# The order of work where the memory projections end, and the place of a tangent's first use

**Profiler page.** One profiled execution on the slowest core, in us unless ns is written; L12 is line 12 of the kernel. 1 busy time (PEld: TensorE's weight loads), 2 busy tenths in 40 slices (PEclk: granted clock), 3 DMA queues, 4 the chain that ended last, 5 costly groups with the idle time before them and its releaser, 6 DMA issues.

```text
span 1891.5 us, 32920 instructions
## 1 busy us (share of the span) xinstructions
PE 1830.4 (97%) x11312; PEld 1610.1 (85%) x11312; DVE 1269.3 (67%) x1928; ACT 1162.1 (61%) x1893; POOL 398.0 (21%) x426
## 2 busy tenths in 40 slices
PE   7899999999899999999999999999999999989998
PEld 6779888898678888888888988889888888788887
DVE  5787675774765866666667866667566665666665
ACT  4475574643545646478737868845588454759863
POOL 1103330230240502011122031212012120541212
PEclk9999999999889999999999999999999999999999
DMA  6425355566433656656644636563656646126562
GB/s 234 150 69 178 107 189 182 188 182 187 135 99 103 191 187 187 186 181 188 219 160 126 196 116 204 189 212 120 205 181 191 215 126 203 56 79 193 190 222 74
DMA packets 86764, 312.11 MB, mean 165 GB/s; under 512 B 10368, under 2 KB 15616, under 8 KB 86400
## 3 DMA queue, kind: packets, MB, share of 16 engines
q1 hardware_dynamic: 86368, 309.01, 52.0%
q10 hardware_dynamic: 288, 1.64, 0.2%
HBM read 309.56 MB, written 1.05 MB: 164 GB/s over the span
## 4 chain that ended last, share of the span: by engine, by line
PE 89%; DVE 6%; ACT 2%; issue 2%; POOL 1%; DMA 0%; POOLq 0%; SPq 0%; DVEq 0%; ACTq 0%
PE pt L500 42%; PE pt L501 21%; PE pt L494 5%; PE pt L495 5%; PE pt L496 5%; DVE w_lo L1845 2%; PE pt L614 1%; PE pt L618 1%; PE pt L616 1%; PE pt L1148 1%; PE pt L929 1%; DVE in_both L1873 1%; ACT w_hi L1259 1%; PE pt L631 0%; PE pt L1051 0%
## 5 line engine op out<-in xcount | busy, mean ns | idle before, releaser
L1845 DVE TENSOR_TENSOR w_lo<-raw,w_hi 128x1024 fp32r<-128x1024 f32 (+2 forms) x548 | 705.6, 1289 | 294.3 <-ACT w_hi L1259 286.1
L1259 ACT ACTIVATE w_hi<-raw 128x1024 fp32r<-128x1024 f32 (+2 forms) x548 | 599.0, 1095 | 407.3 <-PE pt L501 229.6
L500 PE MATMUL pt<-in_both,w_hi 128*128 128x512 f32 x2103 | 742.4, 398 | 0.5 <-DVE in_both L2410 0.5
L501 PE MATMUL pt<-in_both,w_lo 128*128 128x256 f32 x2103 | 589.3, 280 | 0.0
L500 PEld LDWEIGHTS pt<-in_both,w_hi 128*128 128x128 f32 x2103 | 395.3, 188 | 98.5 <-DVE in_both L2410 0.9
L500 PE MATMUL pt<-act_both,w_hi 128*128 128x512 f32 x1309 | 465.1, 400 | 0.0
L501 PEld LDWEIGHTS pt<-in_both,w_lo 128*128 128x128 f32 x2103 | 397.1, 189 | 0.1
L501 PE MATMUL pt<-act_both,w_lo 128*128 128x256 f32 x1309 | 367.3, 281 | 0.0
L500 PEld LDWEIGHTS pt<-act_both,w_hi 128*128 128x128 f32 x1309 | 246.4, 188 | 61.6 <-issue 2.1
L501 PEld LDWEIGHTS pt<-act_both,w_lo 128*128 128x128 f32 x1309 | 247.7, 189 | 0.2
L2582 POOL TENSOR_TENSOR act_both<-scr,act_both 128x256 f32 x88 | 100.4, 1141 | 494.6 <-ACT act_both L1734 494.6
(11 more groups left out here) (322 smaller groups left out, 2306.2 us busy)
## 6 DMA issues: line engine op xcount, KB each, us to landing
raw<-in_fi SPq DMA_DIRECT2D x176, 512.0 KB, 3.7
raw<-in_ff SPq DMA_DIRECT2D x128, 512.0 KB, 3.6
raw<-in_fo SPq DMA_DIRECT2D x64, 704.0 KB, 4.1
raw<-in_dq SPq DMA_DIRECT2D x24, 512.0 KB, 3.7
raw<-in_mq SPq DMA_DIRECT2D x16, 512.0 KB, 3.9
raw<-in_mo SPq DMA_DIRECT2D x16, 512.0 KB, 3.7
raw<-in_rg_u SPq DMA_DIRECT2D x10, 512.0 KB, 3.6
raw<-in_rg_y SPq DMA_DIRECT2D x10, 512.0 KB, 3.7
```

Source lines behind the costliest of these rows:

```text
L500: nc.tensor.matmul(pt[:, b, :], lhs_hi, both.rearrange("p t s -> p (t s)"), start=start, stop=False)
L501: return nc.tensor.matmul(pt[:, b, 0:S], lhs_lo, both[:, 0, :], start=False, stop=stop)
L1259: nc.scalar.activation(w_hi[:, u.slot(), w], raw[:, u.slot(), w], ACT.Copy).then_inc(hi_split, 1)
L1845: v.tensor_tensor(w_lo[:, u.slot(), w], raw[:, u.slot(), w], w_hi[:, u.slot(), w].bitcast(F32), ALU.subtract).then_inc(lo_split, 1)
```

**Starting point.**

| what | value |
|---|---|
| time, median of 3 | 1891.17 us (1890.63 to 1894.45) |
| the profiled execution's own time | 1893.34 us |
| its span | 1891.5 us |
| TensorE matmul busy | 1830.4 us, 97% |
| VectorE busy | 1269.3 us, 67% |
| ScalarE busy | 1162.1 us, 61% |
| GpSimd busy | 398.0 us, 21% |
| chain that ended last | TensorE 89%, VectorE 6%, ScalarE 2%, issue 2% |

**Task.**

```python
mkv = (rms_norm(mem, mem_tok_norm_g) @ w_mem_kv).reshape(B, mem.shape[1], 2, MEM_HEADS, MEM_HEAD_DIM)
mem_k = rms_norm(mkv[:, :, 0], mem_k_g)
mem_v = mkv[:, :, 1]
h = rms_norm(x, mix_norm_g[0])
u = h @ w_in_e[0]      # the first product of the first mixer
```

```python
u = causal_depthwise_conv(u_br, conv_w, conv_b)
gates = jnp.einsum("bsnc,gncd->gbsnd", ublk, gate_w) + gate_b
rec_gate, in_gate = jax.nn.sigmoid(gates[0]), jax.nn.sigmoid(gates[1])
```

**Modification.** ScalarE holds back the split of the last unit that it reads ahead during `mem_v`, splits x first, then that unit, and then issues the transfer of `pool_a`. VectorE copies only the first half of the values inside `tokens`; it takes its part of the split of x, then the held unit, then copies the second half. `in_t` starts when the first half's two banks are free (`follows=True`). `hold` in `tokens` now means the very last unit, which for `in_pool`, with one half, is the same one as before. In the recurrent block ScalarE computes one tangent of one column behind the split that follows u2; its result is not used.

```diff
-            project("in_t", 8, ins, from_in("mix0"), after=lambda: stats("mix0"))
+            project("in_t", 8, ins, from_in("mix0"), after=lambda: stats("mix0"), follows=True)
...
-            units("mem_v", after=mem_k_norms)
+            units("mem_v", after=mem_k_norms, hold=True)
 
             act.wait_ge(in_ready, DC)
             act.wait_ge(sq_ready, DC)
-            act.dma_start(chunks(spare, 0, 8), dram["pool_a"]).then_inc(pool_a_landed, 16)
             act.wait_ge(more_loaded, 32)
 
             act.wait_ge(unit_used, UNIT0["in_t"])
             prepare("mix0", x)
+            split(Pos(UNIT0["mem_v"] + 7 + RING))
+            act.dma_start(chunks(spare, 0, 8), dram["pool_a"]).then_inc(pool_a_landed, 16)
...
                 split(Pos(u + RING))
+                if kind == "u" and i == 2:
+                    nc.scalar.activation(warm, eps, ACT.Tanh)
                 if kind == "gate":
                     decays(i)
...
-                        if not (hold and q == 3):
+                        if not (hold and 4 * n + q == 4 * halves - 1):
                             split(Pos(u0 + 4 * n + q + RING))
...
-            tokens("mem_v", chunks(big, 32, 8), 1024, after_split=mem_k_norms)
+            mem_v = chunks(big, 32, 8)
+            tokens("mem_v", mem_v, 1024, after_split=mem_k_norms, by_dve=1, hold=True)
 
 
             prepare("mix0", x)
+            split(Pos(UNIT0["mem_v"] + 7 + RING))
+            dve.wait_ge(unit_used, UNIT0["mem_v"] + 8)
+            for t in range(2):
+                v.tensor_scalar(mem_v[:, t * 1024 + 512:t * 1024 + 1024], pt[:, 2 + t, :], rcol[:, t:t + 1], None, ALU.mult
+                                ).then_inc(acc_free, 1)
```

**Effect.** The kernel needs nearly the same time, 0.33% less.

| kernel | time, median | ratio to before (95% interval) |
|---|---|---|
| before | 1891.17 us (1886.89 to 1897.84, 19 runs) | 1 |
| after | 1885.72 us (1881.73 to 1889.89, 19 runs) | 0.9967 (0.9958 to 0.9976) |

What follows compares the result with a forecast made beforehand. TensorE was taken to set the time nearly everywhere and behind both places. The terms 3.3 + 1.4 + 1.15 + 1.4 gave 7.2 us off, so 1884.2 us, range 1881.5 to 1888.0; without the clock 4.5 us, 1886.7.

Steps and rivals of the forecast that it cites:

- The gap at the memory projections: End of the memory values: x split at 69.26, first input product near 70.4 instead of 73.69, 3.3 us off the path.
- The weight split, the two copies and the transfer's issue, put behind x, cost nothing: After the memory values: the work put back falls under the first two chunks' work of several us and delays nothing.
- The clock behind the gap: TensorE's 18 matmuls behind the memory values' gap: full clock instead of 0.50 with 1.5 us idling left, another 1.4 us.
- The table load: Recurrent block, between gate accumulators and tangents: 1.28 us load moved into ScalarE's idle time, 0.1 us delay left, 1.15 us saved.
- The clock behind the table load: Recurrent block, behind the tangents' wait: the clock, 0.74 before, holds with the shorter wait, about 1.4 us more.
- The way to the other side: Third conv unit delayed, clock falls behind both gaps, late pool table holds up pooling: near 1892 us; slower overall given 0.03.

**Why the prediction was right, and where a step of it failed.**

The kernel took 1885.72 us (0.9967 of before, 0.9958 to 0.9976); 1884.2 us, range 1881.5 to 1888.0, was forecast. The main cause is the end of the memory projections: with that part of the change alone the kernel took 0.9973 of the time before (0.9959 to 0.9988), 5.1 us less. With the added tangent alone it took 0.9987 (0.9972 to 1.0003), which the times can't tell from nothing; its 1.6 us are read from the traces. At the end of the memory projections TensorE's idle time ahead of the first input product falls from 4.87 to 1.25 us, and the work behind it up to the sums of squares from 7.32 to 5.82 us. The forecast gain of 7.2 us lies inside the measured interval of 4.5 to 7.9 us, so the time alone would not have shown the step that failed; the traces do.

**The gap at the memory projections, forecast 3.3 us: held, 3.6 us.** The forecast took the 1.13 us from ScalarE's first chunk to TensorE's first product from the trace of before and put it behind 69.26 us. TensorE did start 1.12 us after ScalarE's first chunk (69.44 to 70.56 us). One reading beside it was wrong: it said that VectorE copies four banks in the gap. In the trace of before it copied two of them at 61.58 us, long ahead of the gap, and the other two at 71.49 us, behind its own part of the weight unit (1.23 us at 70.35 us), which was left out. The sum used neither, so the number stood; but what had to go from ahead of x were two copies and VectorE's part of the unit.

**The weight split, the two copies and the transfer's issue, put behind x, cost nothing: held.** The weight unit was split at 72.65 us and the banks copied from 74.86 us, both while TensorE worked on the first two output chunks, until 76.38 us.

**The three edits there are no sum of three gains.** With the weight unit alone put ahead of x again the idle time was 3.25 us, with the copies alone put ahead 2.49 us, with the table's issue alone put ahead 1.44 us, against 1.25 us with all three behind x. With only the issue moved, in the kernel before, it was 4.57 us: in the trace of before VectorE ended its part of the unit and its copies at 72.90 us, while ScalarE began x at 72.56 us behind the issue, so one of two chains of about equal length was cut. The issue mattered only behind the weight unit, which waits for the last product: ahead of that wait it ran under TensorE's work.

**The clock behind the gap, forecast 1.4 us: held in size, 1.5 us, but it is not kept in every run.** Behind idle times of 4.99, 4.87, 4.57, 3.25 and 2.49 us the granted clock was at its lower level, 0.50 (1.2 GHz), for some us; behind 1.44, 1.25 and 1.25 us it stayed at 1.00 (2.4 GHz). The Trainium skill, "TensorE: Matmul & The Clock Gate", section "Part 1: The HAM clock gate", says that the gate knows only these two levels, set by how busy TensorE has been, and that the number of slow matmuls at a kernel's start varies from run to run. The first agrees with every stretch of the eight traces here. Of slow matmuls far from the start the traces show the like: in two of the three traces with the short gap the clock fell near 95 us, at small matmuls of 32 rows, where it had stayed up in the six others. Such a fall cost 1.6 us, as much as was gained. Whether it comes in most runs, three traces can't show. The granted clock averaged over the whole kernel speaks against a loss elsewhere: over all runs its mean is 0.989 and 0.990 before (35 and 19 runs), 0.991 to 0.992 with either part of the change alone (12 runs each) and 0.993 with both (19 runs).

**The table load, forecast 1.15 us: held, 1.36 us.** TensorE's wait for the tangents went from 2.40 to 1.04 us, and the load ran where ScalarE had idled 0.98 us. The Trainium skill, "ScalarE: Activation LUTs", section "What ACT_TABLE_LOAD costs", gives 1283 ns for the load and about 1380 ns more for draining the engine. The first agrees with 1.28 us here; the second doesn't show: in the trace of before the split ahead of the load ended at 1020.15 us, the load began at 1020.17 us, and the first tangent began at 1021.46 us, as the load ended. The measurement decides: the load was worth about 1.4 us, not 2.7.

**The clock behind the table load, forecast 1.4 us more: this step failed.** The prediction took it that behind both places nothing but TensorE sets the time, so that faster matmuls shorten the kernel by all they save. The clock did stay at 1.00 there, and with the tangent alone in the kernel before TensorE came 2.76 us sooner to the end of the work ahead of the third gate unit. It then waited 1.18 us (1.17 us in the kernel after), where it had waited for 0.1 us before. What it waited for is a conv chunk that goes through ScalarE and GpSimd. ScalarE, with tangents, decays, weight units and conv chunks, had no idle time for some 13 us, and this chunk came 1.6 us sooner: 1.4 us for the table load, and 0.2 us because the next gate's tangents no longer waited for TensorE. So 1.56 us were left from the conv unit ahead to the third gate unit, not 2.55 (1.15 + 1.4), and of the clock's 1.4 us only 0.2 us were kept.

So the sum of the traces is 5.1 + 1.6 = 6.7 us in place of the forecast 7.2: of one term of 1.4 us only 0.2 us came, and the other three were 0.1 to 0.3 us larger each. That the sum is off by 0.5 us only is in part luck, since these misses have opposite signs. The measured 5.5 to 6.2 us are lower than 6.7, which lies inside their interval. The way to the other side, in which the third conv unit's delay and the late table would eat the gain and the clock would fall all the same, was not seen: the steps of VectorE's conv chain stayed 2.8 to 2.9 us apart, the clock stayed up behind both shorter gaps, and the waits of TensorE where pooling and queries follow were 1.4 and 0.3 us both before and after.

**The difference between two traces is not all the change's.** The spans differ by 7.2 us. Two larger pieces of that lie where nothing was changed: the trace of before has a second stretch at half clock in the neighbourhood attention, worth 4.0 us, which the trace of after lacks, and in the last feed-forward block after is 2.9 us slower at the same granted clock. Smaller pieces, of up to 1.7 us and both signs, nearly cancel. The window rows of that block, from before and from after:

```profile
1750.00:1850.00 100.00, 100.00 (x579) 1.00 0.62 203
```

```profile
1750.00:1850.00 100.00, 100.00 (x568) 1.00 0.63 200
```

**What to carry to other kernels.**

Where a stage boundary idles the engine that sets the time, list for each helper engine what stands between the last product and the first input of the next stage, and ask of each item when its result is needed: only what the next product needs belongs there. Count each helper's chain to its end, since with two of about equal length one edit alone gains next to nothing (0.3 us here) and the set of them 3.6 us. And credit a clock that comes back only up to the next wait: if the engine behind that wait is busy without a break, the faster matmuls turn into idle time.

**What was not expected of the hardware.**

- A transfer's issue by ScalarE runs apart from its arithmetic. With the issue behind x in the program, its record began at 69.74 us amid x's eight chunks, or at 70.40 us ahead of all of them (at 70.98 us). It held up x only where it stood ahead of x. The issue of the same 1 MB took 0.39 us in three traces and 2.4 to 3.2 us in five; why was not tried.
- Matmuls of the same kind, at a granted clock of 1.00 and with TensorE always busy, keep one of two paces over most of a feed-forward block: 579 or 568 of them in 100 us, 173 or 176 ns each. Before had the faster pace in the last block and after had it in the first (527 against 519 in the 90 us from 210 us on). What picks the pace stays open; it moved 1.4 us in the first block and 2.9 us in the last from trace to trace, as much as half of the change.
- The clock fell to 0.50 behind every idle time of 2.38 to 2.49 us, at the gates (three traces) and at the memory projections (one), and behind none of 1.03 to 1.44 us at these two places. The length of the idle time doesn't decide alone: behind one of 2.18 us near 1670 us, which all eight traces have, it fell in one of them, and around one of 1.24 us near 1300 us in three. Near 495 us, between waits of 0.8 to 1.7 us, it fell in all eight.
